# Sorting the experts of a layer by their rows, with half-width tiles for six of them

## The diff under test

The twelve experts in places 4 to 15 are sorted by their row counts, held x 16 + number as the key (key_e, place_e). The first six, places 4 to 9 (SMALL), get tiles of SMALL_CAP = 64 rows; 32 (LESS) is added to their counts and ranks, so that row 64 counts as row 96 and overflows. They take layer 1's product form, a new small_down, and a store of 64 rows. The largest stands in place 15 and keeps the narrow tile. MAXOV goes from 15 to 16, six more pieces of y_rows are cleared, and layer 0's loops over the experts are written out on all engines. Two pieces of work change their place: rows_numbered(0) on PE and overflow_counts(0) on DVE.

```diff
@@ sizes
-MAXOV = 2 * FULL + (2 * NT * P - FULL * (CAP[0] + NARROW + 1) > CAP[0])
+FIXED = 4
+SMALL = range(FIXED, 10)
+SMALL_CAP = 64
+LESS = CAP[0] - SMALL_CAP
...
+MAXOV = 16
@@ store_y
+            if small_place(0, tile):
+                for h in range(2):
+                    nc.scalar.dma_start(to[0:SMALL_CAP, 512 * h:512 * h + 512], yb[64 * h:64 * h + 64, p, 0:512]).then_inc(done, 16)
+                return
@@ PE
+            def small_down(p, w):
+                for c in range(HC):
+                    for h in range(2):
+                        for k in range(2):
+                            o = 512 * h + 256 * k
+                            m = mm(ps[64 * h:64 * h + 64, 5 + k, 0:256], hidT[:, p, c % 2, 64 * (c // 2):64 * (c // 2) + 64],
+                                   w[c // 2][:, c % 2, o:o + 256], c == 0, c == HC - 1)
+                return m
...
-                    do_product(l, p, up, blk(i)).then_inc(sem("block_used"), 1)
+                    do_product(1 if small_place(l, e) else l, p, up, blk(i)).then_inc(sem("block_used"), 1)
...
                 gate_up(l, 0, 0, at["g", l, 0], 0, False)
+                if l == 0:
+                    rows_numbered(0)
                 gate_up(l, 0, 0, at["u", l, 0], 0, True)
...
-                with pe.Fori(0, (NEXP - 2 - first) // 2) as t:
-                    step(2 * t + first, 0, at["g", l, first], t)
-                    step(2 * t + first + 1, 1, at["g", l, first + 1], t)
+                for e in range(4, first):
+                    step(e, e % 2, at["g", l, e], 0)
@@ DVE, router
+                held = ps[:, 1, 256 + 16 * n:272 + 16 * n]
+                if l == 0:
+                    far = NEXP - FIXED
+                    link(V.scalar_tensor_tensor(key_e[:, 0:far], held[:, 0:far], float(NEXP), cst[:, C_E:C_E + far], ALU.mult, ALU.add))
+                    fewer = cmp_c[:, 0:far * NEXP].rearrange("p (e k) -> p e k", e=far)
+                    link(V.tensor_tensor(fewer, key_e.unsqueeze(1).to_broadcast([P, far, NEXP]),
+                                         key_e[:, 0:far].unsqueeze(2).to_broadcast([P, far, NEXP]), ALU.is_lt))
+                    V.tensor_reduce(ov_most, held[:, 0:far], AX_X, ALU.max)
+                    link(V.tensor_reduce(place_e[:, 0:far], fewer, AX_X, ALU.add))
...
+                    link(V.tensor_tensor(held_e, less_e, held, ALU.add))
...
+                    placed(over_experts(place_e), ALU.is_gt)
...
                 if l == 0:
                     first_xgt()
+                    weights(0)
@@ DVE, experts
             def experts(l):
-                if l == 0:
-                    overflow_counts(0)
-                    weights(0)
-                else:
+                if l == 1:
...
                 hidden(l, 0, 0)
                 hidden_t(l, 0, 0)
                 if l == 0:
+                    overflow_counts(0)
                     weights_scaled(0)
                     rows_placed()
@@ POOL
                     pool.dma_start(y_rows[t * CAP[0]:(t + 1) * CAP[0], :], zeros[0:CAP[0], :]).then_inc(sem("y_zero"), 16)
+                for t in SMALL:
+                    pool.dma_start(y_rows[t * CAP[0] + SMALL_CAP:(t + 1) * CAP[0], :], zeros[0:LESS, :]).then_inc(sem("y_zero"), 16)
```

197 lines of the change are left out of this document (130 added, 67 removed).

## What the kernel has to compute

```python
def hier_moe(x, w_group, b_group, w_router, b_router, w_gate, w_up, w_down):
    # top-1 of 4 groups, then the top-2 of its 4 experts; combine (N, 16) holds the weights
    ...
    for e in range(MOE_EXPERTS):
        hdn = jax.nn.silu(x @ w_gate[e]) * (x @ w_up[e])
        y = y + combine[:, e:e + 1] * (hdn @ w_down[e])
    return y
```

## The kernel as it stood

| | us |
|---|---|
| three runs | 981.43, 986.64, 987.1 |
| median | 986.64 |
| span of the profiled execution | 988.0 |
| PE busy in it | 943.3 |
| DVE busy | 618.0 |
| all DMA, mean rate over the span | 316 GB/s |

### One profiled run, no edit

How to read it: one execution, slowest core, us unless ns; L and a number is a source line. 1 busy time by engine, 2 the same in 40 slices (tenths; PEclk the granted TensorE clock), 3 DMA queues, 4 the chain that set the end, 5 groups by cost and what they waited for, 6 DMA issues and landing times.

```text
span 988.0 us, 19912 instructions
## 1 busy us (share of the span) xinstructions
PE 943.3 (95%) x8018; PEld 566.7 (57%) x8018; DVE 618.0 (63%) x1502; ACT 182.4 (18%) x343; POOL 114.0 (12%) x172
## 2 busy tenths in 40 slices
PE   4999999999998999999999998999998999999996
PEld 2443433457445788989888874445645545554442
DVE  2100699869545697776767645648514887777763
ACT  3010022155014110000000003316603100000001
POOL 7010100100500100000000214100010110000000
PEclk9999999999999799999999999999999999999999
DMA  9999957356655999999999957945225999999993
GB/s 314 372 414 414 396 208 303 108 217 261 192 182 181 346 359 358 421 427 428 428 426 428 421 180 274 372 144 199 89 89 185 365 427 424 423 412 427 423 430 161
DMA packets 58781, 312.01 MB, mean 316 GB/s; under 512 B 9725, under 2 KB 19709, under 8 KB 41440
## 3 DMA queue, kind: packets, MB, share of 16 engines
q1 hardware_dynamic: 43632, 277.88, 70.3%
q0 software_dynamic: 9920, 21.20, 6.8%
q10 hardware_dynamic: 5168, 12.06, 3.3%
HBM read 302.76 MB, written 17.25 MB: 324 GB/s over the span
## 4 chain that ended last, share of the span: by engine, by line
PE 79%; DVE 8%; DMA 5%; another core or an unknown queue 2%; issue 2%; ACT 2%; SPq 1%; ACTq 0%; DVEq 0%; POOLq 0%
PE ps L667 51%; PE ps L1123 11%; PE ps L682 3%; PE ps L1011 3%; PE ps L1169 3%; PE ps L1263 2%; DMA ring<-in_moe_w_gate 2%; DMA ring<-in_ada_w 2%; DVE ar L2331 1%; PE ps L1514 1%; DMA ar<-h_rows,sm 1%; DVE ar L2302 1%; SPq L549 1%; PE ps L947 1%
## 5 line engine op out<-in xcount | busy, mean ns | idle before, releaser
L667 PE MATMUL ps<-ring,ar 128*32 128x384 f32 (+6 forms) x3852 | 473.6, 464 | 4.4 <-issue 2.3
L667 PEld LDWEIGHTS ps<-ring,ar 128*32 128x32 f32 (+2 forms) x3852 | 188.0, 120 | 128.5 <-issue 75.7
L1123 PE MATMUL ps<-ring,ar 128*32 128x128 f32 x1488 | 166.5, 274 | 0.0
L1123 PEld LDWEIGHTS ps<-ring,ar 128*32 128x32 f32 x1488 | 163.5, 111 | 3.1
L2302 DVE STREAM_TRANSPOSE ar<-ar 32x256 f32<-32x256 f32 x304 | 132.2, 435 | 6.4 <-DMA ar<-h_rows,sm 2.1
L667 PE MATMUL ps<-xh,ring 128*128 128x512 f32 x256 | 114.0, 597 | 1.4 <-ACT xh L1563 1.4
L667 PE MATMUL ps<-ring,xh 128*128 128x512 f32 x192 | 84.6, 595 | 1.0 <-ACT xh L1574 0.9
L667 PEld LDWEIGHTS ps<-xh,ring 128*128 128x128 f32 x256 | 47.4, 190 | 62.6 <-issue 60.4
L2344 DVE TENSOR_TENSOR ar<-ar,ps 128x384 f32<-128x384 f32 (+2 forms) x33 | 15.9, 482 | 106.8 <-PE ps L1123 63.2
L2480 DVE SCALAR_TENSOR_TENSOR ar<-ar,cpar 128x512 f32<-128x512 f32 x120 | 79.6, 743 | 0.0
L2331 DVE STREAM_TRANSPOSE ar<-ar 32x64 f32<-32x64 f32 x256 | 60.4, 236 | 4.5
(11 more groups left out here) (392 smaller groups left out, 915.9 us busy)
## 6 DMA issues: line engine op xcount, KB each, us to landing
ring<-in_moe_w_gate SPq DMA_DIRECT2D x30, 2048.0 KB, 14.8
ring<-in_moe_w_up SPq DMA_DIRECT2D x30, 2048.0 KB, 12.6
ring<-in_moe_w_down SPq DMA_DIRECT2D x30, 2048.0 KB, 15.9
ring<-in_ada_w SPq DMA_DIRECT2D x24, 2048.0 KB, 14.3
ring<-in_even_w_in SPq DMA_DIRECT2D x4, 2048.0 KB
y_rows<-ar POOLq DMA_DIRECT2D x17, 384.0 KB, 10.6
ring<-in_odd_w_in SPq DMA_DIRECT2D x3, 2048.0 KB, 24.7
y_rows<-ar ACTq DMA_DIRECT2D x16, 288.0 KB, 8.8
```

Of the source, the lines that this page charges most:

```text
L667: return nc.tensor.matmul(o, l, r, start=start, stop=stop)
L1123: m = nc.tensor.matmul(ps[96:128, bank, g * P:(g + 1) * P], xgT[:, p, c, 32 * g:32 * g + 32], w[:, c, 3 * P:HID], start=c == 0 and g == 0, ...
```

## Expected

Layer 0's expert stage was taken as DMA-bound in all but its last 4 us. +6.3 (late start) - 2.4 (stores) - 3.5 (lead) = +0.4 us, on the 986.6 median 987.0, range 981.5 to 992.

## Measured

The edit cost 0.52% of the run time.

| | before | changed |
|---|---|---|
| median, us | 985.28 | 990.21 |
| lowest to highest, 20 runs each | 980.44 to 989.93 | 986.10 to 996.69 |
| span of the profiled execution | 988.0 | 987.2 |

The ratio is 1.0052, 95% interval 1.0036 to 1.0068: the changed kernel is some 5 us **slower**, within the one per cent that I called no change. The interval leaves out 1 all the same: twenty runs of each kernel tell half a per cent from none, where the prediction said that one per cent is the least that can be told. The two profiled spans say the opposite, 0.8 us faster.

The account below looks back on a forecast made before the run.

Parts of the forecast that it names:

- What bounds the stage: Layer 0's experts: DMA at 5.59 us a weight block against TensorE's 5.22, TensorE living on a lead of 4.3 us at the end.
- The late start: Start of layer 0's experts: TensorE waits 4.7 us for mixing weights, gate 4's load goes out later, +7.6 us, +6.3 carried.
- rival (4): Start of layer 0's experts: second wait behind DVE and second slow stretch, +3 to +9 us more; chance 0.13.
- the stores' -2.4 us: Six small experts: each stores 256 KB in place of 384 KB, 0.4 us less each, bounds -3.1 and 0.
- deduction of 1.3 us: Layer 0's landings: 0.6 us for more loads waiting at the start, 0.7 for first blocks landing 5.7 to 6 us apart.
- TensorE's lead, -3.5 us: End of layer 0's experts: TensorE starts a block as it lands instead of 4.3 us later, less some 0.8 us.
- The tail: After layer 0's loop of large experts: two TensorE holes, 5.3 us in all, kept since the code there is the same.
- rival (2): Layer 0's tail: written-out loops close TensorE's holes, -5.3 us on the forecast, 982; chance 0.09.
- rival (3): Six small experts: TensorE's clock falls and stays at half, +21 us, 1008; chance 0.04.
- The chances: Whole kernel time: 981.5 to 992 at 0.60; faster by over 1% 0.11, within 1% 0.77, slower 0.12.

Follow-up runs that it names:

- delayed kernel before: The kernel before with 13 operations of 256 elements added on VectorE between hidden_t(0) and weights_scaled(0): 990.03 us.
- counts early: The changed kernel with overflow_counts(0) moved on VectorE to right behind weights(0) in the router: 982.15 us.
- half loads: Layer 0's places 4 to 15 load 1 MB of each 2 MB weight block: kernel before 982.23 us, changed kernel 969.77 us.
- full-tile one: The changed kernel with the set of small places empty, so all experts compute and store 96 rows: 993.77 us.

## Looking back

### Why the prediction was right in kind and its sum 4.5 us too low

The forecast was 987.0 with a sum of +0.4; the medians say 990.21 and +4.9. The time misses by 3.2 and the sum by 4.5, because before's median had stood at 986.64 by three runs and is 985.28 by twenty. Point by point:

- **What bounds the stage.** Half right. That the transfers stand close behind TensorE and leave it some 4 us was right: small tiles brought 4.2 of 28.7. "Bound by DMA in all but its last 4 us" was put badly. In before TensorE ends the stage (229.5 us with whole loads and with half), and the transfers are a second limit that the small tiles run into. (A small expert's landings were put at 16.1 us; 16.8 less the 0.4 of the stores is 16.4. It changes nothing in the sum.)
- **The late start.** The pieces came as forecast in the profile: index columns 1.7 us later (325.50 against 323.77; 1.8 forecast), VectorE's product after up 0 at 347.18 (1.3 later, 1.3 forecast), the wait 4.7 (4.7 forecast), half clock behind it (1.7 lost, 1.0 forecast). The sum is 8.1 and 7.5 in two profiles against 7.6; that it comes so close is in part luck, since the half clock ahead of it moves a start by some 3 us. It is carried: undoing the largest piece gave 7 to 8 us back. What carries it isn't the landings alone, as I had it: TensorE's own delay counts as much, as the delayed kernel before shows (+5.0 us with no wait for weights behind it). Of rival (4) only 0.5 us came, and that in one profile of two.
- **The first step that failed** is the stores' -2.4 us, with "The gathers move the same rows in all; sorting only puts the short ones first". The stores did fall by their share (2.0 us by the queue, 2.1 by the row). The 2.4 was a little too much for a reason of its own: it shares the queue's 6.8% of 150 us among nine stores, but the 3.93 MB beside it are ten stores of 384 KB, 1.02 us each, so a third less is 0.34, six times 2.0. What cancels it was put at nothing: short first means long last, and the long experts' gathers stand where the engines are full, +1.6 us by the row and 1.3 by the queue, and the written-out code up to 0.4. The term is near zero.
- **The second** is the deduction of 1.3 us by which +7.6 became +6.3, for loads that catch up. With counts early the start is 7.3 us earlier and the row 214.3, without it 214.2 and 214.9: nothing is caught up. Only the delayed kernel before has a row 0.8 us shorter, no more than two profiles of one kernel differ.
- **TensorE's lead, -3.5 us.** In the second profile of before down 14's weights are there 4.4 us ahead of their use, in the changed kernel 0.05: 4.35 us gone, 0.85 more than forecast.
- The sum as measured: 8.1 (start) + 1.0 (from gate 4's load to the landing of down 14's weights, 209.9 in place of 208.9) - 4.4 (lead) - 0.3 (down 14 to the last copy, 15.9 in place of 16.2) = +4.4 us, as between 594.29 and 598.73. For the second part I had -3.7 (the stores and the catching up), 4.7 too low, and the lead gave back 0.85 of it: the miss lies there. The changed kernel's second profile has +7.5, +0.2, -4.3 and -0.2, +3.2 in all. So the second part is between nothing and 1 us by two profiles, and what its last part up to 1 us consists of isn't shown.
- **The tail.** I kept 5.3 us of holes because the code there is the same. They are in one of four profiles with loops (before twice, delayed, half loads), and in none of the ten with written-out loops. So the profile that I built on was a sample 4.7 us above the usual, and "1.4 us above the median" compared a span with times that count some 2 us more. The sign set down for rival (2), that the last products follow without a hole, came true in the changed kernel and means nothing, because the kernel before runs without them too. Rival (2), and the rule of the Trainium skill ("Runtime: NRT & Kernel Launch", Instruction fetch mechanics) by which unrolling is preferred, are neither shown nor refuted by one occurrence in four. What makes the holes stays open.
- **Half clock in the small experts**, rival (3): no. Of the twelve waits for weights, up to 2.8 us long, two are followed by a stretch at half clock of 3.4 us (from 445.2 and 506.7, behind waits of 2.4 and 2.1 us), and the clock came back each time, as I argued; the longest wait, ahead of 473.5, has none behind it. The Trainium skill ("TensorE: Matmul & The Clock Gate", HAM oscillation) describes a kernel in which waits for DMA of some 3 to 5 us bring the low clock back in every tile; with the shorter waits of this trace it did not come to that. The two stretches cost nothing, since TensorE waited for weights again behind each (0.3 us at 450.1, 0.5 us at 540.3). The one behind the mixing weights stood where nothing covered it.
- **The chances** as listed add up to 1.10, since the ranges overlap (982 and 990 to 992 lie in the forecast's own range); those by size (0.11, 0.77, 0.12) add up to 1.

### What to carry to other kernels

When two engines are within a few per cent of each other in a stage, making one of them 12% faster is worth little more than the distance between them, here 4 us of 28.7; what can still be lost is the start, because both engines count from it. Work moved on an off-path engine has to be placed in an idle stretch of it that ends before the next hand-over: the same eighteen small operations, 5.7 us long, cost 7 to 8 us behind hidden_t(0) and made nobody wait 20 us earlier. A sort moves the large work to one end: ask what else that work brings with it (here gathers), and whether the engines are full there. And compare intervals inside the stage (from its first load to its last result) in two profiles at least, before a difference of spans is believed.

### What was not expected of the hardware

A wait of 4.7 us on TensorE (4.5 in the delayed kernel) was followed by half clock in all six profiles that have it. In four of them, the changed kernel's two among them, it began behind the wait and lasted 3.4 us. In the full-tile one and in the changed kernel with half loads it fell during the wait already (granted 0.50 from 366 and from 362 us, with the engine idle) and lasted 6.8 us. Each microsecond of it under work cost half a microsecond: the wait and half of the slow time behind its end add up to the 6.3 to 7.4 us by which gate 4's load falls further behind the load before. The clock was granted low for 6.8 us as well in 620 to 630 us of one profile of the unchanged kernel and not in the other. Code itself takes DMA time: written-out loops raised the instruction queue from 0.2% to 0.9% of the engines' time in a stretch in which they are full.
